# Layer 0 projections of a two-layer diffusion backbone: where VectorE modulates the first tile of each block, and the buffers of its rotary steps

**Profiler page.** One profiled execution on the slowest core, in us unless ns is written; L12 is line 12 of the kernel. 1 busy time (PEld: TensorE's weight loads), 2 busy tenths in 40 slices (PEclk: granted clock), 3 DMA queues, 4 the chain that ended last, 5 costly groups with the idle time before them and its releaser, 6 DMA issues.

```text
span 1202.1 us, 18879 instructions; the slowest of 8 cores (1181.0 to 1202.1 us)
## 1 busy us (share of the span) xinstructions
PE 1020.6 (85%) x6189; PEld 416.2 (35%) x6260; DVE 631.6 (53%) x829; ACT 695.4 (58%) x909; POOL 109.7 (9%) x171
## 2 busy tenths in 40 slices
PE   5679999869898998998898887599899899988874
PEld 1234444533232332332344443244343333333321
DVE  0538666642414132324478887562413868776664
ACT  1336744559798988988766653322134767764421
POOL 4111020000000000000001112100100000001222
PEclk9878777879999999999899999799899999989877
DMA  9993453582111020506002334820420213024666
GB/s 176 169 252 52 93 96 47 71 140 49 37 44 40 13 64 8 100 18 140 36 36 89 126 120 143 173 27 1 64 33 10 25 30 62 1 54 71 140 158 192
DMA packets 58331, 96.11 MB, mean 80 GB/s; under 512 B 17399, under 2 KB 39383, under 8 KB 57853
## 3 DMA queue, kind: packets, MB, share of 16 engines
q0 software_dynamic: 39952, 40.57, 24.1%
q1 hardware_dynamic: 18286, 54.33, 14.7%
HBM read 100.53 MB, written 16.81 MB: 98 GB/s over the span
## 4 chain that ended last, share of the span: by engine, by line
PE 55%; DVE 15%; issue 11%; DMA 10%; ACT 7%; another core or an unknown queue 1%; DVEq 1%; POOL 0%; SPq 0%; ACTq 0%; POOLq 0%
PE PS L768 6%; PE PS L1529 6%; PE PS L779 5%; PE PS L1436 5%; PE PS L784 4%; DMA YT<-w_ada 4%; ACT ARENA L827 4%; PE PS L800 3%; PE PS L1506 3%; PE PS L946 2%; PE PS L1204 2%; PE PS L1196 2%; PE PS L1541 2%; PE PS L1561 2%; DVE ARENA L1098 2%
## 5 line engine op out<-in xcount | busy, mean ns | idle before, releaser
L827 ACT ACTIVATE ARENA<-PS 128x1024 bf16<-128x1024 f32 (+1 forms) x296 | 279.1, 1013 | 43.3 <-PE PS L768 41.9
L1623 ACT ACTIVATE ARENA<-PS 128x1024 bf16<-128x1024 f32 (+1 forms) x112 | 108.1, 993 | 63.4 <-PE PS L1541 63.3
L768 PE MATMUL PS<-ARENA 64*128 64x512 bf16 (+1 forms) x592 | 116.1, 389 | 18.6 <-ACT ARENA L827 9.5
L779 PE MATMUL PS<-ARENA 128*64 128x512 bf16 (+1 forms) x592 | 118.0, 395 | 9.4 <-DVE YT L841 9.2
L784 PE MATMUL PS<-ARENA 128*64 128x512 bf16 (+1 forms) x592 | 114.8, 384 | 5.9 <-DVE ARENA L837 5.5
L1529 PE MATMUL PS<-HT,W 128*128 128x512 bf16 (+1 forms) x394 | 92.1, 376 | 3.1 <-issue 2.6
L847 DVE TENSOR_SCALAR YT<-PS,VT 128x512 bf16<-128x512 f32 (+1 forms) x20 | 13.9, 697 | 143.5 <-PE PS L800 143.5
L946 PE MATMUL PS<-HT,W 128*128 128x512 bf16 (+1 forms) x318 | 71.2, 379 | 9.8 <-ACT ARENA L1029 6.0
L1436 PE MATMUL PS<-W,YT 128*128 128x512 bf16 x249 | 63.0, 411 | 14.4 <-DVE YT L1674 13.8
L768 PEld LDWEIGHTS PS<-ARENA 64*128 64x128 bf16 x592 | 30.4, 93 | 128.5 <-issue 128.5
L963 PE MATMUL PS<-ARENA,YT 128*128 128x512 bf16 x278 | 67.4, 392 | 4.1 <-DVE YT L1086 1.5
(11 more groups left out here) (224 smaller groups left out, 1602.3 us busy)
## 6 DMA issues: line engine op xcount, KB each, us to landing
YT<-w_ada POOLq DMA_DIRECT2D x12, 1024.0 KB, 14.2
XTB<-x SPq DMA_DIRECT2D x16, 512.0 KB, 8.1
xs<-ARENA SPq DMA_DIRECT2D x16, 512.0 KB, 2.8
W<-w_in POOLq DMA_DIRECT2D x6, 1024.0 KB, 29.5
ARENA<-xs POOLq DMA_DIRECT2D x12, 512.0 KB, 6.9
out<-ARENA SPq DMA_DIRECT2D x12, 512.0 KB, 6.5
ARENA<-ARENA SPq DMA_DIRECT2D x64, 82.7 KB, 2.1
ARENA<-x SPq DMA_DIRECT2D x10, 512.0 KB, 4.3
```

What stands on the lines that cost most here:

```text
L768: m = pe.matmul(PSt[n % 2][:, h * 512:h * 512 + qn], KT[64 * h:64 * (h + 1), kt * 128:(kt + 1) * 128], QT[64 * h:64 * (h + 1), p, q0:q0 + ...
L779: pe.matmul(bank(4 + u % 2)[64 * h:64 * (h + 1), 0:qn], VA0[:, kt, 128 * h:128 * h + 64], PTs[n % 4][:, h, 0:qn], start=first, stop=last)
L827: act.activation(PTs[n % 4][:, :, 0:qn], PSt[n % 2][:, :].rearrange("p (a n) -> p a n", a=2)[:, :, 0:qn], AF.Exp, scale=0.125).then_inc(at ...
L1623: act.activation(PT[n % 3][:, :, 0:used], PSt[n % 2][:, :].rearrange("p (h q) -> p h q", h=2)[:, :, 0:used], AF.Exp).then_inc(ne_a, 1)
```

**Old kernel.**

| | us |
| --- | --- |
| median of 3 runs | 1203.7 |
| runs | 1189.98, 1203.7, 1204.06 |
| profiled execution | 1203.68 |
| its span, slowest core (core 4) | 1202.1 |
| spans of the other cores | 1181.0 to 1195.6 |
| TensorE busy on core 4 | 1020.6 (85%) |
| ScalarE busy | 695.4 (58%) |
| VectorE busy | 631.6 (53%) |
| GpSimd busy | 109.7 (9%) |

**Task.**

```
h  = rms_norm(x, norm_g) * (1 + scale) + shift        # 2048 tokens
hc = rms_norm(xc, norm_g) * (1 + cscale) + cshift     # 256 context tokens
u  = h @ w_in                                         # uc = hc @ w_in
a_val, a_gate = u[..., :512], u[..., 512:1024]
q, k, v = ...                                         # 8 heads, 2 kv heads, of 64
q = axial_rope(rms_norm(q, qn_g)); k = axial_rope(rms_norm(k, kn_g))
y_b = blocked_attn(q, concat([ck, k]), concat([cv, v]))
y_a = conformer_conv(a_val, a_gate, ...)              # a_val * sigmoid(a_gate), ...
```

**Modification.** The modulation of tiles 8, 12 and 16 (the first of blocks 2, 3 and 4) is done at the end of the first part of the block two before its own, ahead of the rotary part, and no longer behind it. It writes HB0[0], so the rotary part no longer uses HB0[0]: swapped values have the two buffers XSs, and turn(q) waits for finish(q-2) where it waited for finish(q-3). The third buffer of RRQ stays in HB0[1]; the wait of a modulation for the rotary part moves to tiles 9, 13 and 17, which write there.

```diff
@@ dve_modulate0
-        if t >= 8 and t % 4 == 0:
+        if t >= 8 and t % 4 == 1:
             dve.wait_ge(px_out, 5 * (t // 4 - 1))
         dve.tensor_tensor(HB0[t % 2], xn0(t), S0[wsel(t)], op=ALU.add).then_inc(nm_hb, 1)
@@
-    XSQ = [XSs[0], XSs[1], HB0[0].bitcast(F32)]
@@ turn(q) (and the same buffers in finish(q))
-            U, XS = UQ[q % 5][:, 0:bn], XSQ[q % 3][:, 0:bn]
+            U, XS = UQ[q % 5][:, 0:bn], XSs[q % 2][:, 0:bn]
             dve.wait_ge(px_u, q + 1)
-            if q % 3 == 2:
-                dve.wait_ge(nm_tr, min(4 * (q // 5) + 8, NT))
-            if q >= 3:
-                dve.wait_ge(px_out, q - 2)
+            if q >= 2:
+                dve.wait_ge(px_out, q - 1)
             dve.stream_shuffle(XS, U, SWAP).then_inc(px_sh, 1)
@@ dve_l0, for each block b
             for cc in range(4):
                 n = 4 * b + cc
-                if 4 * b + 4 + cc < NT:
+                if 4 * b + 4 + cc < NT and (b == 0 or cc > 0):
                     dve_modulate0(dve, 4 * b + 4 + cc)
...
+            if 4 * b + 8 < NT:
+                dve_modulate0(dve, 4 * b + 8)
             if b == 0:
                 dve.wait_ge(d_rope, 32)
             for i in range(5):
```

**Predicted.** TensorE on core 4, at granted clock 0.79 in the projections, was taken as nearest to a bound. Gains of 5.0 + 4.0 + 3.5 - 0.75 = 11.7 us took 1203.7 to 1192.0; range 1180 to 1200.

**Effect.** The kernel now needs 1.4% less time.

| | us |
| --- | --- |
| before, beside it (median of 4 runs) | 1203.88 |
| after (median of 4 runs, 1177.46 to 1183.13) | 1180.52 |
| ratio | 0.9864 [0.9821, 0.9906] |
| profiled execution of after, its span (core 3) | 1180.97, 1179.4 |
| again: before 1192.26 (24 runs), after 1182.8 (7 runs) | ratio 0.9928 [0.9901, 0.9955] |

The kernel is faster, by less than the 2% that a few runs can tell. The medians are of all runs, while each ratio leaves out the runs in which a whole die was slowed by a lower clock, so the first ratio isn't 1180.52 / 1203.88. How much the change is worth depends on which runs of before stand beside it: a core can be granted a lower clock in one execution and not in the next. The profiled execution of before (1203.68) had that on cores 4 and 5; in the two later comparisons few runs had it.

A forecast was written before the change was run, and what follows sets the result against it.

The forecast's parts named there:

- forecast near 92.0: VectorE, block 0: the first shuffle still starts near 92.0, as the moved modulation fits the idle gap, costing 0 us.
- forecast 90.8: SP's queue: tile 12's load is issued near 90.8, some 20 us earlier than before.
- The conditioning weights that were to be late by 0.6: Block 0 to 1: row 1's weights land at 123.1, TensorE asks at 122.5, so 0.6 us of wait.
- Tile 13's load, given 0.6 as well: Block 0 to 1: tile 13's load, issued at 114.2 and taking 8 to 9 us, ends in time to within 0.6.
- The sum: Core 4, projections of layer 0: block gains 5.0 + 4.0 + 3.5 less 0.75 for two buffers, 11.7 us.
- Rival A: No core at the low clock, VectorE bounds a block; 9.5 us from 1190 gives 1180; chance 0.17.
- gain of 9.5: Rival A's gain over the blocks: 5 to 10.4 us in all, upper part taken since VectorE had idle time.
- blocks of 34.2 to 34.9: Rival A's VectorE work per block: rotary chain, modulations, small steps and the 3.96 ahead, 34.2 to 34.9 us.
- The forecast proper: Whole kernel, core 4 staying slowest at its low clock: 1192.0 us from 1203.7; chance 0.65.
- gain of 11.7: Core 4: TensorE's waits removed in three blocks, less 0.75 in the last block, 11.7 us less.
- signs for a core at 0.79: TensorE on a core at 0.79: rotary parts (L608) of successive blocks follow each other by 37.6, 37.3 and 36.3 us.
- In blocks 0 to 3 the 0.75 lies beside TensorE's work: Shuffles waiting for finish(q-2) cost 0.25 a turn, 0.75 a block, hidden in blocks 0 to 3, paid in the last.

The follow-up runs named there:

- e5: The changed kernel with the second step of each early modulation done three times on the same data; ratio 0.9995 to before, stage 151.5 us.
- e2: The kernel before with two buffers for swapped values and the changed kernel's wait, modulations left where they were; ratio 1.0037 to before, stage 155.7 us.
- e7: The changed kernel, two buffers kept, with tiles 9, 13 and 17 modulated directly behind the rotary part; ratio 0.9889 to before, stage 140.8 us.
- e1: The changed kernel with a third buffer for swapped values in its own memory, so no shuffle waits for finish(q-2); ratio 0.9909 to before, stage 141.3 us.
- e6: The changed kernel with a third buffer for swapped values and tiles 9, 13, 17 modulated directly behind the rotary part; ratio 0.9880 to before, stage 139.4 us.
- e8: e6 once more, unchanged, beside e7 and the changed kernel; ratio 0.9883 to before, stage 138.1 us.

**Why the prediction was right and wrong.**

**Right: what the moved modulation does.** It lies in the gap (first shuffle at 91.41, forecast near 92.0), the stand at the head of each block is gone, tile 12's load starts at 89.88 (forecast 90.8), and the square behind it waits 0.2 us. e5 shows that the gap is what hides it. The conditioning weights that were to be late by 0.6 are not in core 4's waits after; on four others they were, by 0.3 to 1.1 us. Tile 13's load, given 0.6 as well, came 3.2 too late for its square on core 5.

**Wrong: the clock of core 4.** The sum was made on core 4 with its 0.79 and started from 1203.7, and neither was the kernel's own: core 4 of the unchanged kernel has a span of 1184.5 in the second comparison. Rival A, held at 0.17, is what came: no core at the low clock, VectorE the bound, 1180 for 1180.5. Its gain of 9.5, from 1190, stands against 8.4 to 8.6 measured, and its blocks of 34.2 to 34.9 against 34.5 to 36.3, once 37.0. The forecast proper was 1192.0, and 1180.52 lies at the very edge of a range that reaches down to 1180 for A's sake. That A's blocks come so near is in part luck: it has VectorE at work without a pause to the end of the block, where the chain above has TensorE from the second tile on, and its terms, with small steps of 0.6, add up to 33.9 to 34.5. The forecast's own gain of 11.7 and the signs for a core at 0.79 (37.6, 37.3, 36.3) weren't tested: no such core was in a profile of after. The step that failed is thus the base of the sum, "so the sum is made on core 4", and with it the choice between the case and its rival. The trace had what spoke for A: six of eight cores, and one run in three at 1190.

**Wrong: "In blocks 0 to 3 the 0.75 lies beside TensorE's work".** The size was nearly right (0.22 a turn for 0.25), its cover not. At the full clock a delay of VectorE's chain is paid wherever a modulation follows it, so the wait is paid in four blocks of five: 2.1 us in e2 and some 2.6 by the turns, against 0.75 in the forecast. The gain itself adds up best on TensorE. Its stands for modulations fall from 13.9 to 8.0, which is 5.9; the clock behind these stands (last section) gives back some 1.9 to 2.6; together 7.8 to 8.5, measured 7.8 to 9.0 on the profiles. That is an account made afterwards, and it leaves out the smaller waits.

**Missed: the next stand.** With the first tile in time, TensorE waits 2.4 to 3.2 us for the second. The forecast's sum on core 4 had no such wait; a core at the full clock has one in every block, since VectorE does the value times sigmoid, tile 9's modulation and a row one after another behind the chain. e7 takes half of it away by order alone, 8.0 to 4.2.

**The rule on semaphores.** The Trainium skill, "VectorE: DVE Perf Modes", section "The DRAIN you can't avoid", has a semaphore cost nothing beside the drain, for eight copies in a row. Here, a shuffle behind a multiplication, 0.80 against 0.62 says otherwise, and the stage in e1 and e2 shows that it is paid.

**What stays open.** Why cores 4 and 5 had 0.79 in that execution isn't known. The Trainium skill, "TensorE: Matmul & The Clock Gate", section "Seeing it yourself", has the limiter take a whole die. Here it was half a die, by the stretch view of before: core 5 has 0.79 beside core 4's, core 6 0.92.
```profile
88.00:131.00 43.00, 38.77 (x195) 18.04 (x193) 29.37 (x44) 25.10 (x39) 6.18 (x9) 0.79 0.42 87
...
88.00:131.00 43.00, 37.62 (x211) 18.36 (x212) 30.20 (x45) 27.61 (x43) 6.11 (x11) 0.92 0.38 89
```
The last 6.00 us, in which TensorE waits for the last block's rotary chain, weren't worked on.

**What to carry to other kernels.**

Before the slowest core is made the base of a sum, ask whether its clock is a property of the kernel or of that execution: if one run of three lacks it, make the sum for both, and look which engine is the bound in each. An instruction moved into an idle gap is free only for as much as the gap is long, so measure what is left of it, and look at once for the operation that the waiting engine will want next: putting that one first gave another 0.4%, at no cost. The intervals of the two ratios overlap, so that this rests on the stage and on the core spans.

**What had not been expected of the hardware.**

After the same stand of 3.19 us, at the same place of the same program, TensorE's next eight products take 1.89 us on one core and 3.15 on another. After, core 0:
```profile
185.79 0.61 PE L330 MATMUL PS<-identb,YT 128*128 128x128 bf16 x8 [3.19 <-DVE YT L323]
186.23 1.89 PE L590 MATMUL PS<-HT,W 128*128 128x512 bf16 x8
```
After, core 3:
```profile
186.50 0.61 PE L330 MATMUL PS<-identb,YT 128*128 128x128 bf16 x8 [3.19 <-DVE YT L323]
186.94 3.15 PE L590 MATMUL PS<-HT,W 128*128 128x512 bf16 x8
```
The stretch view has the granted clock over these products, core 0 from 185.90 and core 3 from 186.60:
```profile
185.90:188.10 2.20, 2.20 (x17) 1.22 (x16) 0.24 (x1) 1.02 (x1) 0.00 (x0) 1.00 0.00 0
...
186.60:190.10 3.50, 3.50 (x17) 1.56 (x16) 0.24 (x1) 1.02 (x1) 0.00 (x0) 0.61 0.00 0
```
Eight products in 1.89 us is TensorE at 2.4 GHz, granted 1.00; 3.15 has it at the lower level of 1.2 GHz for part of them, granted 0.61. Counted over the eight cores and three stands of each profile, that is the group behind the stand:

| kernel | stands, us | slow groups of 24 |
| --- | --- | --- |
| e2 | 5.0 to 5.5 | 24 |
| before, unchanged | 4.5 to 4.9 | 24 |
| e5 | 3.3 to 4.4 | 24 |
| after, three profiles | 2.3 to 3.2 | 12, 14, 15 |
| e1 | 16 of 1.7 to 1.9, 8 of 2.9 | 0 and 5 |
| e7 | 1.2 to 1.4 | none |
| e6, e8 | under 1 | none |

So a stand cost TensorE more than its length: in all cases in before, e2 and e5, in half or more of them in after, and in none in e6, e7 and e8. It is why the length of a block falls into two values 1.7 us apart: block 0 of after, from L607 to L607, lasts 34.55 us on core 0 (87.79 to 122.34), whose group took 1.89, and 36.24 on core 4, whose group took 3.23. The change and the order share the gain: before, unchanged, has three slow groups a core, after 1.5 to 1.9, e7 none. At 1.7 us each the change gets 1.9 to 2.6 us from it beyond the length of the stands, and the order of e7 2.6 to 3.2, a part of which goes into its longer waits for loads. e1, e2 and e5 change VectorE's work alone, and the count follows the stand. What decides between one case and the next of the same length, no run shows.
